# Second gate applied in the drain of the expert outputs, and the final mix in two operations per token half

## The edit

In the loop and behind it, DVE takes both PSUM banks, and multiplies by the gate instead of copying; ACT's copy is gone. DVE waits once for the gate rows. SP and PE wait for DVE's two operations. Behind the loop ACT does one small root on a spare tile, then waits for the mixed rows. DVE waits for the gathers itself, and mixes each half in two operations: first row times its weight plus residual, then second row times its weight plus that.

```diff
--- before.py
+++ after.py
@@ -258,8 +258,8 @@
          amp_done res_done silu_out g_prod gH_done gL_done fT_done
         router_in logits_mm route_step route_exp pos_mm items_done tok_tr tok_out dest_done slots_zero scattered
         xtok_tr xtok_out gdiag_done g2_mm g2_out x_rows_in x_tr2 xe_hi xe_lo
-        e_hi e_lo e_used e_silu e_prod g_tr e_gH e_gL y_act y_dve row_free y_last
-        mix0 mix1 mixed res2_done fsq_done froot_done f_done pad_zero bd_zero""".split()
+        e_hi e_lo e_used e_silu e_prod g_tr e_gH e_gL y_dve row_free y_last
+        mixed res2_done fsq_done froot_done f_done pad_zero bd_zero""".split()
     sem = {n: nc.alloc_semaphore(n) for n in names}
     unit_full = [nc.alloc_semaphore(f"unit_full{s}") for s in range(RING)]
     first_full = [nc.alloc_semaphore(f"first_full{i}") for i in range(KD)]
@@ -462,8 +462,7 @@
 
             def store_rows(x, row):
 
-                sp.wait_ge(sem["y_act"], x + 1)
-                sp.wait_ge(sem["y_dve"], x + 1)
+                sp.wait_ge(sem["y_dve"], x * 2 + 2)
                 inc(sp.dma_start(ys[bass.ds(row, CAP), :], yrow[:, :]), "row_free", 16)
 
             sp.wait_ge(sem["e_lo"], RAW_CREDIT)
@@ -486,8 +485,7 @@
                 e = sp.value_load(item_e[0:1, bass.ds(x + 1, 1)], min_val=0, max_val=NE - 1)
                 for i in range(NR):
                     load(x + 1, i, e)
-            sp.wait_ge(sem["y_act"], n_items + 1)
-            sp.wait_ge(sem["y_dve"], n_items + 1)
+            sp.wait_ge(sem["y_dve"], n_items * 2 + 2)
             inc(sp.dma_start(ys[bass.ds(n_items * CAP, CAP), :], yrow[:, :]), "y_last", 16)
             for t in range(2):
                 sp.wait_ge(sem["f_done"], t + 1)
@@ -809,11 +807,6 @@
                     act.wait_ge(sem["x_tr2"], x * 2 + r + 1)
                     inc(copy(xeH[:, 4 * r:4 * r + 4, :], bank[B_T[r]][:, :].rearrange("p (k n) -> p k n", n=P)), "xe_hi")
 
-            def y_half(x, base):
-                act.wait_ge(sem["row_free"], x * 16 + 16)
-                act.wait_ge(sem["e_used"], base + USED_CREDIT)
-                inc(copy(yrow[:, 0:512], bank[B_Y[0]][:, :]), "y_act")
-
             act.wait_ge(sem["mm_done"], USED[-1])
             inc(copy(table[:, :], eps[:, :]), "e_used", USED_CREDIT)
             e_hi(0, 0)
@@ -832,19 +825,14 @@
                     for c_ in range(3):
                         if i == W1_END[c_] + 5:
                             e_silu(x, c_)
-                    if i == 4:
-                        y_half(x, x * EUNITS)
                     if i in G_AT:
                         g_round(x, *G_AT[i])
                     e_hi(x, i)
                 g_round(x, *G_AT[EUNITS])
                 e_hi(x + 1, 0)
                 e_hi(x + 1, 1)
-            y_half(n_items, n_items * EUNITS)
-
+            inc(nc.scalar.activation(table[:, :], eps[:, :], ACT.Sqrt), "table_in")
             for t in range(2):
-                act.wait_ge(gathered[t], 2 * 16)
-                inc(copy(yg[:, 2 * t, :], yg[:, 2 * t, :], scale=col[:, t, 4:5]), "mix0")
                 act.wait_ge(sem["res2_done"], t + 1)
                 inc(nc.scalar.activation(yg[:, 2 * t + 1, :], yg[:, 2 * t, :], ACT.Square, accum_out=fsum[:, t:t + 1]), "fsq_done")
                 act.wait_ge(sem["fsq_done"], t + 1)
@@ -1289,10 +1277,13 @@
             def y_half(x, base):
                 dve.wait_ge(sem["row_free"], x * 16 + 16)
                 dve.wait_ge(sem["e_used"], base + USED_CREDIT)
-                inc(V.tensor_copy(yrow[:, 512:D], bank[B_Y[1]][:, :]), "y_dve")
+                for h in range(2):
+                    half = slice(h * 512, (h + 1) * 512)
+                    inc(V.tensor_tensor(yrow[:, half], bank[B_Y[h]][:, :], g2b[:, half], ALU.mult), "y_dve")
 
             e_lo(0, 0)
             e_lo(0, 1)
+            dve.wait_ge(sem["g2_out"], 2)
             dve.wait_ge(sem["items_done"], 2)
             n_items = dve.value_load(n_items_t[0:1, 0:1], min_val=NE, max_val=ITEMS)
             with dve.Fori(0, n_items) as x:
@@ -1313,12 +1304,11 @@
 
             for t in range(2):
                 z = yg[:, 2 * t, :]
-                dve.wait_ge(sem["mix0"], t + 1)
-                inc(V.scalar_tensor_tensor(z, yg[:, 2 * t + 1, :], col[:, t, 5:6], z, ALU.mult, ALU.add), "mix1")
-                dve.wait_ge(sem["mix1"], t + 1)
-                inc(V.tensor_tensor(z, z, g2b[:, :], ALU.mult), "mixed")
+                dve.wait_ge(gathered[t], 2 * 16)
+                dve.wait_ge(sem["xtok_out"], 4)
+                inc(V.scalar_tensor_tensor(z, z, col[:, t, 4:5], xtok[:, t, :], ALU.mult, ALU.add), "mixed")
                 dve.wait_ge(sem["mixed"], t + 1)
-                inc(V.tensor_tensor(z, z, xtok[:, t, :], ALU.add), "res2_done")
+                inc(V.scalar_tensor_tensor(z, yg[:, 2 * t + 1, :], col[:, t, 5:6], z, ALU.mult, ALU.add), "res2_done")
             for t in range(2):
                 z = yg[:, 2 * t, :]
                 dve.wait_ge(sem["froot_done"], t + 1)
@@ -1637,8 +1627,7 @@
                 if q % 2 == 0:
                     pe.wait_ge(sem["e_gL"], x * 6 + 2 * c + q // 2 + 1)
                 if c == 0 and q == 0:
-                    pe.wait_ge(sem["y_act"], x + 1)
-                    pe.wait_ge(sem["y_dve"], x + 1)
+                    pe.wait_ge(sem["y_dve"], x * 2 + 2)
                 for z in range(2):
                     b = 2 * q + z
                     for n, (l_, r_) in enumerate(split3(gbH, gbL, wh[s], wl[s])):
```

## What the kernel has to compute

```python
top_p, top_i = lax.top_k(probs, 2)
top_p = top_p / sum(top_p)                       # two weights per token
y = sum over e of comb[:, e] * swiglu(h, w1[e], w3[e], w2[e])
x = x + g2x * y                                  # g2x: one value per column of 1024
return x * rsqrt(mean(x * x) + EPS) * final_g
```

## The kernel as it stood

| | us |
|---|---|
| median of 3 runs | 1798.35 (1797.59 to 1799.34) |
| the profiled execution: its time | 1796.68 |
| its span in the trace | 1794.9 |
| PE busy | 1633.4 (91%) |
| DVE busy | 1242.9 (69%) |
| ACT busy | 1015.9 (57%) |
| first and last drain into `yrow` begin at | 920.6 and 1765.8 |

### Its profile

The page is one execution under the profiler, slowest core; times in us unless marked ns, Lnnn a source line. Parts: engine busy times, 40 slices in busy tenths (PEclk is TensorE's granted clock), DMA queues, the critical chain, the costliest instruction groups (busy, mean ns, idle before and its releaser), DMA issues.

```text
span 1794.9 us, 22062 instructions
## 1 busy us (share of the span) xinstructions
PE 1633.4 (91%) x8191; PEld 1307.6 (73%) x8191; DVE 1242.9 (69%) x1262; ACT 1015.9 (57%) x923; POOL 86.8 (5%) x126
## 2 busy tenths in 40 slices
PE   5699768999999997786879999999999999999993
PEld 3556446888788885664768888888888888888882
DVE  1635455655556656465478989898988888888884
ACT  2425733422221124467367868787877777787873
POOL 4001100010010010010010000000000000000000
PEclk8899979999999999897879999999999999999997
DMA  9366635553545554330389999999999999999995
GB/s 340 118 185 208 193 111 141 164 188 108 165 139 175 179 165 149 91 104 13 128 320 372 400 353 406 366 388 364 395 375 386 376 377 387 370 397 360 400 353 196
DMA packets 205334, 466.87 MB, mean 260 GB/s; under 512 B 10873, under 2 KB 110017, under 8 KB 205281
## 3 DMA queue, kind: packets, MB, share of 16 engines
q1 hardware_dynamic: 200240, 451.81, 69.8%
q0 software_dynamic: 4992, 14.32, 2.9%
q10 hardware_dynamic: 48, 0.01, 0.0%
HBM read 448.08 MB, written 18.02 MB: 260 GB/s over the span
## 4 chain that ended last, share of the span: by engine, by line
issue 50%; PE 37%; ACT 5%; DVE 4%; DMA 2%; SPq 1%; POOL 0%; POOLq 0%; ACTq 0%; DVEq 0%
PE bank L1396 31%; PE bank L1426 2%; DMA raw<-in_w_in 1%; PE bank L1386 1%; PE bank L1409 1%; SPq L441 1%; DVE rstd L961 1%; ACT w_hi L569 1%; PE bank L1491 1%; ACT h L637 1%; DMA glu_by_taps<-glu_rows 1%; DVE rec_conv L1049 0%; PE bank L1446 0%; PE bank L1500 0%; DVE w_lo L905 0%
## 5 line engine op out<-in xcount | busy, mean ns | idle before, releaser
L569 ACT ACTIVATE w_hi<-raw 128x2048 fp32r<-128x2048 f32 (+1 forms) x375 | 680.9, 1829 | 314.4 <-PE bank L1629 92.2
L1254 DVE TENSOR_TENSOR w_lo<-raw,w_hi 128x2048 fp32r<-128x2048 f32 (+1 forms) x317 | 678.9, 2169 | 101.2 <-ACT w_hi L569 101.2
L1396 PE MATMUL bank<-h_hi,w_hi 128*128 128x512 f32 (+1 forms) x736 | 288.6, 392 | 55.8 <-DVE h_lo L978 37.1
L1396 PE MATMUL bank<-h_hi,w_lo 128*128 128x512 f32 (+1 forms) x736 | 277.6, 377 | 0.0
L1396 PE MATMUL bank<-h_lo,w_hi 128*128 128x512 f32 (+1 forms) x736 | 277.5, 377 | 0.0
L1629 PE MATMUL bank<-w_hi,xe_hi 128*128 128x512 f32 x864 | 256.5, 378 | 1.5 <-DVE xe_lo L1286 1.5
L1629 PE MATMUL bank<-w_hi,xe_lo 128*128 128x512 f32 x864 | 252.3, 373 | 0.0
L1629 PE MATMUL bank<-w_lo,xe_hi 128*128 128x512 f32 x864 | 252.1, 373 | 0.0
L905 DVE TENSOR_TENSOR w_lo<-raw,w_hi 128x2048 fp32r<-128x2048 f32 (+1 forms) x58 | 130.2, 2252 | 140.2 <-ACT w_hi L569 140.2
L1396 PEld LDWEIGHTS bank<-h_hi,w_hi 128*128 128x128 f32 x736 | 144.3, 196 | 93.2 <-issue 45.1
L1629 PEld LDWEIGHTS bank<-w_lo,xe_hi 128*128 128x128 f32 x864 | 153.0, 189 | 30.0
(11 more groups left out here) (219 smaller groups left out, 1542.1 us busy)
## 6 DMA issues: line engine op xcount, KB each, us to landing
raw<-in_moe_w SPq DMA_DIRECT2D x250, 1024.0 KB, 7.8
raw<-in_moe_w SPq DMA_DIRECT2D x72, 768.0 KB, 5.8
raw<-in_w_mod SPq DMA_DIRECT2D x40, 1024.0 KB, 6.2
raw<-in_ffn_w SPq DMA_DIRECT2D x30, 1024.0 KB, 5.5
raw<-in_w_in SPq DMA_DIRECT2D x16, 1024.0 KB, 6.4
first_mod<-in_w_mod SPq DMA_DIRECT2D x8, 1024.0 KB, 19.8
raw<-in_w_out SPq DMA_DIRECT2D x8, 1024.0 KB, 6.1
x_by_slot<-zeros SPq DMA_DIRECT2D x12, 512.0 KB, 7.3
```

The costliest lines, as they stand in the source:

```text
L569: return nc.scalar.activation(dst, src, ACT.Copy, scale=scale)
L1254: inc(V.tensor_tensor(wl[s][:, 0:n], raw[i % NR][:, 0:n], wh[s][:, 0:n].bitcast(F32), ALU.subtract), "e_lo")
L1396: last = mm(dst, l_[:, w_], r_[:, k, sel], start=(n == 0), stop=(n == 3 * k_n - 1))
```

## A guess before measuring

TensorE was taken to set the pace in the loop, with everything serial behind it. Saving 7.41 us in the mix less 0.60 in the last drain gave 6.8 us gain: 1791.5 us, range 1789.0 to 1795.0.

## On the chip

The kernel needs nearly the same time, 0.31% less.

| | before | after |
|---|---|---|
| median, us (10 runs each) | 1799.29 (1796.15 to 1800.80) | 1792.72 (1791.56 to 1795.53) |
| ratio | | 0.9969, 95% interval 0.9960 to 0.9979 |
| profiled execution: time / span | 1796.68 / 1794.9 | 1792.65 / 1790.8 |
| PE busy | 1633.4 (91%) | 1635.9 (91%) |
| DVE busy | 1242.9 (69%) | 1245.7 (70%) |

The change makes the kernel faster by 0.31%; the ratio's interval puts the gain between 3.8 and 7.2 us. The ratio is taken over all the runs and isn't the quotient of the two medians; these lie 6.57 us apart, which is inside the interval too.

The account below looks back on a forecast made before the run.

Parts of the forecast that it names:

- The gate's move: Last drain behind the loop: 1.29 us on DVE where two copies ran side by side, plus 0.60 us before store and gathers.
- The loop: Loop over expert items: DVE gets 0.60 us more per item, its idle 23 us in 200 covers it, counted as nothing.
- a way to a slower kernel: In the loop: late weight-slot release, TensorE waits about 1 us in nine items, near 1800.6 us; slower by over 0.2%: 0.03.
- The table load: Behind the loop: the table load falls into the wait for the gathers, off the chain of the final mix.
- The prediction's 8.26 us: Behind the loop, first gathered half's landing to last multiply: 8.26 us instead of 15.67, so 7.41 us less.
- a late gather of the second half: Final mix behind the loop: if the second half's gather lands a little late, it costs some tenths of a us.

## Looking back

### Why the prediction was right, with its sizes checked

**The outcome.** Forecast were 1791.5 us and a gain of 6.8 us; measured were 1792.72 us and a ratio of 0.9969, which is a gain of 3.8 to 7.2 us. The traces allow a finer comparison, because the loop's length and the time ahead of it can be set aside: from the start of the last drain to the end of the last multiply the kernel before took 25.95 us and the kernel after 19.35, that is 6.60 us less.

**The main cause** is that the mix of the two token halves, behind the loop, no longer goes through ACT. Before, ACT had to scale the second half's rows behind the first half's square, table load and root, so the second half's mix began only after the first half's root. With that order alone changed (ACT scales both halves before the first square) and every operation kept, the stretch from the first gathered half to the last multiply fell from 15.67 to 11.72 us, which is 3.95 of the 7.35 us that the change takes out of it. The other 3.40 us are operations that are no longer there: six DVE operations in a row took 7.52 us in that experiment, the four of the changed kernel 5.30 us, and the first scaling with its hand-over took 1.18 us. The split holds with the order changed first; the new order with the gate left in the mix was not run.

**The gate's move.** The prediction put 0.60 us for it on the path, for DVE draining both banks where ACT and DVE had shared them. From the last drain's start to its store it was 1.48 us against 0.94, so 0.54. On its own, with the old order and the table load left as they were, the gate's move took 2.52 us off the mix and gave 0.54 back in the last drain. The measured ratio of 0.9994 (0.9985 to 1.0004) can't be told from no change, nor from these 2 us. With the gate out of the mix, two operations per half are enough. In the drain the multiply takes 0.68 us and the copy that it replaces on DVE 0.69, so DVE's own bank carries its gate at no cost. This agrees with the Trainium skill, "VectorE: DVE Perf Modes", section "Why PSUM operands drop a tier", which says that a float32 operation with a PSUM operand runs at the plain rate: by it the copy has no faster mode here that the multiply would forgo.

**The loop.** The prediction counted nothing for it, since from 1200 to 1400 us TensorE was busy in all of the 200 us and DVE idle in 23 of them. It took 847.83 us in both kernels. With the loop's drain done four times over (4.86 us in each pass instead of 1.29) it took 848.61 us, as in two kernels with the new drain done once (848.64 and 848.66) and in two with the old drain (848.62 and 848.68). The prediction also named a way to a slower kernel: a late release of weight slots, with the transfers already at a share of 1.00. It didn't occur even then.

**The table load.** The prediction said that the early load falls into the wait for the gathers. There it was wrong, at no cost: the load ran at 1761.20 us, before the last drain, since ACT has no last drain to wait for. Its worth depends on the order: the early load alone, in the kernel before, shortened the stretch by 1.28 us, the load's duration. With the early load taken out of the changed kernel, the load fitted into ACT's idle time, and ACT still waited 0.58 us for DVE; in that execution the second half had landed late. With a second half that lands in time the early load would be worth at most about 0.1 us, an estimate from the 1.28 us load and the 1.22 us by which ACT was idle between the root and the next square in the changed kernel. That case wasn't run. So the line for the early load adds next to nothing to this change, although a load of 1.28 us stood in the 15.67 us of before. The Trainium skill, "ScalarE: Activation LUTs", section "What ACT_TABLE_LOAD costs", gives 1.283 us for the load, with which the trace agrees, and adds a drain of about 1.38 us for every switch. No such drain shows here: in the kernel before the root started 0.01 us behind the load, and removing the load from the path moved the end by 1.28 us and not by 2.66.

**Where the last tenths went.** The prediction's 8.26 us from the first gathered half to the last multiply measured 8.32: the second gathered half landed at 1782.07, when the first half's mix had just ended, and DVE started on it some 0.06 us later than it would have otherwise. That is made up by the last drain, 0.54 us longer and not 0.60. What remains between 6.8 and 6.60 us is a term that the prediction put at nothing, the way from the store's issue to the first landed half: 9.55 us against 9.34. This way took from 9.25 to 9.92 us over the seven traces, 9.25 to 9.50 with the old drain and 9.43 to 9.92 with the new one, so 0.21 us is within what it differs by from one execution to the next, and nothing here shows that the change lengthens it. The prediction's warning that a late gather of the second half costs some tenths was right: in the two other executions of the new order (one without the early load, one with the loop's drain done four times) the second half left DVE idle for 0.74 us, and the stretch was 8.97 and 8.98 us.

### What to carry to other kernels

Read a serial tail for the engine that both halves of the work pass through in order: here ACT's place in the order was worth 3.95 us with no operation removed, more than the 3.40 us of the four operations that were dropped. When an operation comes off a path, ask what it stands beside in the new order; the early table load was worth 1.28 us in one order and next to nothing in the other. Work for an engine that isn't the bottleneck could be moved into this loop at no cost, and adding six times the intended load (3.57 us an item against 0.60) showed that there was room to spare; the same operation behind the loop is on the path and cost 0.54 us.

### What the runs showed of the hardware

The rise of TensorE's clock at the loop's start isn't at a fixed distance from its first product. Busy time of each engine (count), granted clock, DMA share and GB/s by stretch, first of the kernel before and then of the one in which only ACT scales the second half earlier, behind the loop:

```profile
core 0: us, PE busy (x) PEld busy (x) DVE busy (x) ACT busy (x) POOL busy (x), PEclk, DMA share, GB/s
918.00:921.00 3.00, 2.99 (x7) 2.41 (x8) 2.01 (x1) 3.00 (x3) 0.00 (x0) 0.50 0.84 341
921.00:922.00 1.00, 1.00 (x4) 0.77 (x4) 1.00 (x2) 1.00 (x2) 0.00 (x0) 0.56 0.00 0
922.00:925.00 3.00, 3.00 (x15) 2.48 (x14) 3.00 (x3) 2.85 (x2) 0.00 (x0) 1.00 0.81 247
```

```profile
922.00:925.00 3.00, 3.00 (x8) 2.32 (x8) 3.00 (x3) 2.51 (x3) 0.00 (x0) 0.50 0.46 120
925.00:928.00 3.00, 3.00 (x14) 2.45 (x14) 3.00 (x3) 1.85 (x2) 0.00 (x0) 1.00 1.01 380
```

TensorE had waited for rows, done eight transposes and waited 1.5 us more, and began the loop at 918.01 and 919.02 with a granted clock of 0.50, which is 1.2 GHz. The wait for rows wasn't the same in the two, as the transposes' lines of their timelines show:

```profile
914.58 1.94 PE L1600 MATMUL bank<-shape_consts,xe_rows 128*128 128x128 f32 x8 [8.93 <-DMA xe_rows<-x_by_slot]
```

```profile
915.58 1.94 PE L1601 MATMUL bank<-shape_consts,xe_rows 128*128 128x128 f32 x8 [10.26 <-DMA xe_rows<-x_by_slot]
```

The clock went to 1.00, 2.4 GHz, at about 921.9 in the one and 925.0 in the other, 3.9 and 6.0 us after the first product. The loop's length goes with it: 847.83 us in the kernel before and in the changed kernel, where the rise came 3.9 and 3.8 us after the first product, and 848.61 to 848.68 us in the five others, where it came after 5.9 to 6.0 us. The lower clock for 2.1 us more would cost about half of that, an estimate near the 0.8 us seen. The changed kernel and the same kernel without its early table load have one code in the loop and fall on either side, so it isn't the change. The wait for rows sorts the kernels the same way: TensorE had stood idle 8.9 us in the two with the early rise and 10.2 to 10.4 us in the five others. That is seven single executions, and none varied the wait by itself, so what decides the rise stays open. That the kernels before and after fell on the same side, and their loops could be compared to a hundredth, was luck.
